# Prompt attention: the two groups of a kind as neighbours, their score matmuls issued together

**Trace summary.** The page is one execution under the profiler, slowest core; times in us unless marked ns, Lnnn a source line. Parts: engine busy times, 40 slices in busy tenths (PEclk is TensorE's granted clock), DMA queues, the critical chain, the costliest instruction groups (busy, mean ns, idle before and its releaser), DMA issues. The chain is left out here.

```text
span 2869.2 us, 38954 instructions
## 1 busy us (share of the span) xinstructions
PE 2530.7 (88%) x12826; PEld 1966.0 (69%) x12826; DVE 1467.5 (51%) x3474; ACT 748.0 (26%) x1333; POOL 259.6 (9%) x227
## 2 busy tenths in 40 slices
PE   5749998653976899996999989999999999999999
PEld 4525555432753477765899978888887888888887
DVE  1324444335632278787777753333325555555554
ACT  2003333221102223222333432222223222322221
POOL 0000000000100013233000001111101000000000
PEclk9869998665557999997999999999999999999999
DMA  4042002310004023212344556666657767677674
GB/s 155 6 144 73 23 0 74 104 45 24 1 18 140 0 85 99 78 55 66 134 168 172 197 202 209 204 207 206 207 193 250 246 233 251 234 242 243 235 251 145
DMA packets 192783, 403.04 MB, mean 140 GB/s; under 512 B 18797, under 2 KB 112957, under 8 KB 183430
## 3 DMA queue, kind: packets, MB, share of 16 engines
q1 hardware_dynamic: 173974, 334.82, 34.5%
q0 software_dynamic: 18736, 67.38, 6.9%
HBM read 329.26 MB, written 76.72 MB: 141 GB/s over the span
## 5 line engine op out<-in xcount | busy, mean ns | idle before, releaser
L1458 PE MATMUL ps<-pu_h_parts,pu_uT_parts 128*128 128x512 f32 x3072 | 736.3, 395 | 0.0
L2065 PE MATMUL ps<-pd_v_parts,pd_w_parts 128*128 128x512 f32 x3072 | 699.1, 390 | 7.1 <-DVE pd_w_parts L2130 7.1
L2065 PEld LDWEIGHTS ps<-pd_v_parts,pd_w_parts 128*128 128x128 f32 x3072 | 578.4, 188 | 127.9 <-DVE pd_w_parts L2130 7.5
L1458 PEld LDWEIGHTS ps<-pu_h_parts,pu_uT_parts 128*128 128x128 f32 x3072 | 571.3, 189 | 114.2
L1481 DVE TENSOR_TENSOR pu_uT_parts<-ps,pu_uT_parts 128x512 fp32r<-128x512 f32 x256 | 164.9, 686 | 426.7 <-ACT pu_uT_parts L1466 425.1
L2126 DVE TENSOR_TENSOR pd_v_parts<-pd_v,pd_v_parts 128x1024 fp32r<-128x1024 f32 x128 | 157.0, 1226 | 295.7 <-ACT pd_v_parts L2092 295.7
L2092 ACT ACTIVATE pd_v_parts<-pd_v 128x1024 fp32r<-128x1024 f32 x128 | 135.6, 1060 | 478.0 <-PE ps L2065 467.0
L1473 ACT ACTIVATE pu_act<-ps 128x512 f32<-128x512 f32 x128 | 76.5, 598 | 557.8 <-PE ps L1458 557.7
L1449 PE MATMUL ps<-ident,pu_u 128*128 128x128 f32 x1024 | 137.3, 278 | 45.8 <-PEq L1523 18.9
L1449 PEld LDWEIGHTS ps<-ident,pu_u 128*128 128x128 f32 x1024 | 120.0, 143 | 60.1 <-issue 46.9
L1466 ACT ACTIVATE pu_uT_parts<-ps 128x512 fp32r<-128x512 f32 x256 | 138.8, 597 | 26.3 <-PE ps L1449 26.3
(11 more groups left out here) (370 smaller groups left out, 2721.0 us busy)
## 6 DMA issues: line engine op xcount, KB each, us to landing
pu_u<-in_peer_u SPq DMA_DIRECT2D x128, 512.0 KB, 3.7
pd_v<-in_peer_v SPq DMA_DIRECT2D x64, 1024.0 KB, 7.5
acts<-pu_act SPq DMA_DIRECT2D x128, 256.0 KB, 2.1
gm<-gm_block SPq DMA_DIRECT2D x8, 4096.0 KB, 12.1
pd_act<-acts SPq DMA_DIRECT2D x64, 512.0 KB, 3.6
pd_gates<-gm SPq DMA_DIRECT2D x64, 512.0 KB, 4.9
sa_kv<-in_cache_kv SPq DMA_DIRECT2D x64, 256.0 KB
ps_wq<-in_peer_wq SPq DMA_DIRECT2D x8, 1024.0 KB, 5.3
```

What stands on the lines that cost most here:

```text
L1458: mm = pe.matmul(S.ps[:, 2 + r % 2, :], S.uT[:, r % 2, a, k, :], S.hs[:, b, k, :], start=(k == 0 and a == b), stop=(k == KD - 1 and a == 1))
L2065: mm = pe.matmul(S.ps[:, i, :], ws[:, r, a, t * P:(t + 1) * P], vs[:, r, b, c * 512:(c + 1) * 512], start=(first and a == b), stop=(last a ...
```

**Starting point.**

| | before |
|---|---|
| median of three runs | 2869.83 us |
| profiled execution, its time | 2870.89 us |
| its span | 2869.2 us |
| mean granted clock of TensorE, share of full | 0.908 |
| TensorE matmul busy | 2530.7 us (88%) |
| VectorE busy | 1467.5 us (51%) |
| ScalarE busy | 748.0 us (26%) |

**Reference program.**

```python
logits = jnp.einsum('btghd,bngd->bghtn', qg, kc).astype(jnp.float32) * scale + head_bias(rel_bias, d_cmp)
p_cmp = jax.nn.softmax(jnp.where(mask, logits, NEG), axis=-1) * mask
o_cmp = jnp.einsum('bghtn,bngd->btghd', p_cmp.astype(vc.dtype), vc).reshape(B, Tq, H_NSA, DK)
...
    logits = jnp.einsum('bqghd,bgqkld->bghqkl', qb, kg).astype(jnp.float32) * scale + bias     # selected
...
    logits = jnp.einsum('bqghd,bsgd->bghqs', qb, kb).astype(jnp.float32) * scale + head_bias(rel_bias, d)   # window
    p = jax.nn.softmax(jnp.where(mask, logits, NEG), axis=-1)
    return jnp.einsum('bghqs,bsgd->bqghd', p.astype(vb.dtype), vb)
...
o_nsa = g[:, :, 0] * o_cmp + g[:, :, 1] * o_slc + g[:, :, 2] * o_win
```

**Modification.** The list of units has the two groups innermost, so that units 2i and 2i+1 are of the same tile and kind and of groups 0 and 1. In even steps TensorE issues the scores of units k and k+1, in odd steps none. The list is read by all engines; `turn`, `values`, the fills and the loops of VectorE and ScalarE are otherwise as they were.

```diff
-    units = [(t, g, kind) for t in range(4) for g in range(G) for kind in ("slc", "win", "cmp")]
+    units = [(t, g, kind) for t in range(4) for kind in ("slc", "win", "cmp") for g in range(G)]
     NU = len(units)
...
                         for k in range(NU + 2):
-                            if k < NU:
+                            if k < NU and k % 2 == 0:
                                 scores(j, k)
+                                scores(j, k + 1)
                             if 1 <= k <= NU:
                                 turn(j, k - 1)
                             if k >= 2:
```

**Effect.** New time over old: 0.9893, so faster.

The changed kernel takes 2841.99 us (median of 4 runs, 2839.83 to 2845.72), the kernel before beside it 2872.19 us. The ratio is 0.9893, 95% interval 0.9878 to 0.9909: some 31 us faster. The prediction was 2851 us with a range of 2840 to 2863.

A forecast was written before the change was run, and what follows sets the result against it. TensorE was taken to bound prompt attention, and so the kernel. Sharing up to 17 us plus overlap 8.5 gave a ceiling of about 26; less a quarter, 2870 - 19 = 2851 us, 8 times in 10 between 2840 and 2863.

The forecast's parts named there:

- TensorE bounds the stage, and the stage's loss or gain is the kernel's: Prompt attention, 270 of 2869 us: TensorE is busy 259.5 us, so time its queue loses, stage and kernel lose.
- Sharing entry, exit and gap, 0.35 us for each of 48 scores, 17 us: Score matmuls made neighbours share 0.2 us of entry and exit and a 0.15 us gap: up to 17 us.
- Overlap of the second pass of one group with the first of the other, one pass of four, 8.5 us: Paired scores on different partition halves: one of four passes is hidden, 0.43 to 0.11 us a pair, 8.5 us in all.
- The row that the forecast leaned on: Another stage's half-height matmuls, cited as already overlapping: 96 of 907 ns make only 18.4 us busy, 192 ns each.
- A ceiling of 26 us: Prompt attention: sharing and overlap together save at most about 26 us, before a quarter is taken off.
- A quarter of the gain lost to turns that wait for exponentials, as wide units come four in a row, in the steps without scores: Turns of probabilities in steps without scores may wait for exponentials of bunched wide units; a quarter is taken off.
- The times given for it, 2.45 us of VectorE against steps of 2.85: Wide units four in a row: VectorE needs about 2.45 us for each, against TensorE steps of 2.85 us.
- The new waits for logits two units back are loose: Score matmuls' new waits: the logits of two units back are always done; no size given.
- The side on which it could have ended otherwise, no overlap and no sharing, 2876 us: TensorE also waits some 0.4 us at each of 16 wide pairs: about 2876 us; slower given 0.04, within 0.3% 0.14.

**Why the kernel became faster, and where the prediction was right and wrong.**

**Main cause.** The two score matmuls that became neighbours read different halves of the 128 partitions and run at the same time. A pair 512 columns wide takes 1.06 us, a single one took 1.05, and the trace shows its four passes start in twos. With everything as in the change but both groups' scores read from partitions 0 to 63, the pair takes 1.91 us and the kernel 2858.6 us, ratio to the kernel before 0.9954; the change itself has 0.9893. The difference, 0.0061 of 2869 us, is some 17 of the 31 us gained (15.9 us of the stage in the traces: 256.7 - 240.8).

**Second cause.** Neighbours also gain when they read the same half. With the pair kept together on one half the stage is 10.1 us shorter (266.8 - 256.7) than with the change's two halves but a turn (the transposes of the probabilities) put between the two members. Two single matmuls 512 wide take 2.10 us, the pair on one half 1.91, so neighbours save 0.19 us; and a projection matmul (L522) before a score (L532) holds the queue for 0.80 us, before a turn (L542) for 0.70, so each score that no longer stands alone saves a gap of 0.1 us. The changed kernel's timeline:

```profile
378.90 0.87 PE L522 MATMUL ps<-w_in_later_columns,hT 128*128 128x388 f32 x2
379.70 0.41 PE L532 MATMUL ps<-kcT,mix 64*128 64x31 f32 x4
...
381.38 0.87 PE L522 MATMUL ps<-w_in_later_columns,hT 128*128 128x388 f32 x2
382.08 0.27 PE L542 MATMUL ps<-ident,mix 128*31 128x128 f32 x1
```

What the 0.1 us before a score consists of is not shown.

**The rest.** The order of units alone is worth some 4 us (2866.25 us, ratio 0.9986, interval 0.9975 to 0.9997), and the early issue of the second score adds hardly anything (2865.71 us with the second score still issued a step early but a turn between the two). In the traces the stage of 271.4 us loses 3.5 by the order, 1.1 by the early issue, 10.1 by neighbours on one half and 15.9 by the two halves: 30.6 us.

Point by point:

- *TensorE bounds the stage, and the stage's loss or gain is the kernel's.* Right. TensorE's total busy time fell by 34.4 us, the stage is 30.6 us shorter, and the rest of the kernel takes 2392.3 us after and 2392.4 before.
- *Sharing entry, exit and gap, 0.35 us for each of 48 scores, 17 us.* Right in kind, too large. It measures about 10 us. Sharing was 0.19 us a pair at 512 columns and 0.1 at 7 and 15 columns (at 7, one alone 0.31 and a pair on one half 0.54), not 0.2, with a gap of 0.1 and not 0.15, an estimate for which the rows named show no figure; and about 2 of the 12 us that these add up to did not reach the stage.
- *Overlap of the second pass of one group with the first of the other, one pass of four, 8.5 us.* This is the step that failed, and it was the largest error. Two passes of four vanish: both passes of the second group run beside those of the first, as 1.06 us for four passes shows, each of 512 columns. TensorE's busy time on the scores is 20.8 us less with the two halves than with one (54.75 - 33.92). The row that the forecast leaned on said more already: in a later stage half-height matmuls of 907 ns each made only 192 ns of busy time each, far more than one pass in four overlapped, though those are 64*32 in the trace and the scores 64*128.
- *A ceiling of 26 us.* Missed, for that reason in the main: the kernel gained some 31 us.
- *A quarter of the gain lost to turns that wait for exponentials, as wide units come four in a row, in the steps without scores.* The wait was right in kind, too large in size: TensorE's weight loads at the turn wait 20.0 us for ScalarE instead of 9.0, but its matmuls sit idle there only 6.6 us instead of 2.1, and of 34.4 us less work 30.6 reached the stage, so about a ninth was lost. The waits stand mostly in the steps without scores, as forecast. Four wide units in a row are not enough to open them: with the new order alone those of the weight loads came to 9.4 us, with the pairs read from one half to 3.6. They rose once TensorE's own time for a pair had fallen to that of one score. A narrow pair (7 to 31 keys) put between the wide ones raised them to 28.1 us, with the stage 5.1 us longer and the kernel at 2846.84 us; why is not shown. The times given for it, 2.45 us of VectorE against steps of 2.85, do not stand in the rows named, which show 1.45 us of logits for a wide unit (400.35 to 401.80) and no step. Elsewhere in that trace the logits of two 512-wide units start 2.49 us apart (391.78 - 389.29) and their scores on TensorE 2.83 us (399.19 - 396.36).
- *The new waits for logits two units back are loose.* Right: they fell from 13.2 to 2.7 us.
- *The side on which it could have ended otherwise, no overlap and no sharing, 2876 us.* It didn't happen; both were there.

So the direction was right, 2841.99 us lies at the low end of 2840 to 2863, and the sum was some 12 us short of the gain. In time of the stage, with the quarter taken off each term of the forecast, overlap brought 15.9 us for 6.4, sharing 10.1 for 12.7, and the order with the early issue 4.6 for nothing, as no term stood for it. The range held, by 2 us, because it was wide enough for an overlap twice the forecast one and a term left out, with sharing put too high on the other side.

**What to carry to other kernels.**

Where float32 matmuls read 64 of the 128 partitions each, try an order in which two on different halves are direct neighbours in TensorE's queue: here the second was then free (1.06 us for a pair of 512 columns, 1.05 for one alone), and one turn over all 128 partitions between them took that away (1.06 and 1.05 us). In every kernel here the two wrote different PSUM banks; one bank was not tried. Cost such a pair as one member, with both passes of each: that is what the scores here took. Then look at what the shorter matmuls uncover: here TensorE's weight loads waited 11 us more for the exponentials, and another place for the narrow units made that 19, so the order of units is worth a measurement of its own.

**What was not expected of the hardware.**

- Two float32 matmuls on different halves overlap in both of their passes: four passes of 512 columns in 1.06 us. The prediction took it that only the second pass of one and the first of the other overlap. The trace shows them start in twos instead: two from 373.96 us on, two more between 374.48 and 374.52. With both matmuls on one half a single pass starts at 386.75 and no other before 387.28. Which of the four passes start together the records do not name, nor what brings them together.
- The overlap holds for very narrow matmuls too: 0.34 us for a pair of 31 columns from two halves, 0.62 us for one from the same half (393.39 - 392.77). The second may hold a little waiting: the exponentials of the unit turned behind it end at 393.34 us, 0.05 before the turn starts.
- The order of units alone, with every score issued singly, saved 3.5 us of the stage, though no engine had less to do; part of it may lie in the waits of scores for logits, 6.6 us instead of 13.2. The cause was not separated further.
